# Fifth expert's home laid out like the merged branches, its first load split by token tile

## The edit

The home of place 4 (and 10, 16, 22, 28) gets another layout: w1/w3 takes the latent columns of `merged`, 8 runs of 2 KB a partition with 512 B between them, and the first half of w2 takes the context columns, 8 runs of 512 B, while the second half follows behind `merged` as one run of 4 KB. With this layout a token tile of `merged` is free once the output product has passed it, and the first load is cut along the tiles: the first half of w2 behind the context tile, then a quarter of w1/w3 (8 runs of 512 B a partition) behind each latent tile. Later loads of this home are whole for w1/w3 and in two pieces for w2. TensorE reads the home through strided views, and the last piece of w2 keeps its old place in the order. The whole diff:

```diff
@@ -160,7 +160,8 @@
 NBUF = 6
 
 W13_PIECES = [4 if 2 <= i < NBUF else 1 for i in range(len(STREAM))]
-W2_PIECES = [2 if 2 <= i < NBUF or i % NBUF == NBUF - 1 else 1 for i in range(len(STREAM))]
+SPREAD = 4
+W2_PIECES = [2 if 2 <= i < NBUF or i % NBUF in (SPREAD, NBUF - 1) else 1 for i in range(len(STREAM))]
 
 
 def pieces_until(pieces, i):
@@ -306,6 +307,8 @@
         first_hot = [r_ckv[:, D + P * t:D + P * (t + 1)] for t in range(LT)] + [r_qr[:, 0:P]]
         wexp = [[x[:, 0:W13], x[:, W13:EW]] for x in (r_a, r_c, r_w, r_ys, r_bv)]
         wexp.append([r_h[:, 0:W13], r_h[:, W13:W13 + D], r_ys[:, EW:EW + D]])
+        spread_w13 = merged[:, :, 0:NLAT]
+        spread_w2 = [merged[:, :, NLAT:NT], r_bv[:, KD * NT:KD * NT + D]]
         x_wexp = r_bv[:, 0:EW]
         x_rows = xg[:, (LAST - 1) % 2, :]
         slot_g2 = [sqbuf[:, 0:512], r_d[:, 2 * D:2 * D + 512]]
@@ -671,21 +674,30 @@
                 gate_unit(u)
 
             sp.wait_ge(s_oTd, 4)
-            def load_piece(i, dst, lo, hi, done):
+            def load_piece(i, dst, lo, hi, done, cut=None):
                 u, e = STREAM[i]
                 w = (a["w_e"][bass.ds(e_x, 1), :, lo:hi].rearrange("a p n -> (a p) n") if e is None
                      else a["w_e"][e, :, lo:hi])
-                sp.dma_start(dst, w).then_inc(done, 16)
+                if len(dst.shape) == 3:
+                    w = w.rearrange("p (k n) -> p k n", k=KD)
+                sp.dma_start(dst, w if cut is None else w[:, :, cut]).then_inc(done, 16)
+
+            def load_spread_w13(i, t=None):
+                cut = None if t is None else slice(t * P, (t + 1) * P)
+                load_piece(i, spread_w13 if t is None else spread_w13[:, :, cut], 0, W13, w13_loaded[SPREAD], cut)
 
             def load_w13(i, js=None):
+                if i % NBUF == SPREAD:
+                    load_spread_w13(i)
+                    return
                 n = W13 // W13_PIECES[i]
                 for j in range(W13_PIECES[i]) if js is None else js:
                     load_piece(i, wexp[i % NBUF][0][:, j * n:(j + 1) * n], j * n, (j + 1) * n, w13_loaded[i % NBUF])
 
-            def load_w2(i):
-                homes = wexp[i % NBUF][1:]
+            def load_w2(i, js=None):
+                homes = spread_w2 if i % NBUF == SPREAD else wexp[i % NBUF][1:]
                 n = 2 * D // W2_PIECES[i]
-                for j in range(W2_PIECES[i]):
+                for j in range(W2_PIECES[i]) if js is None else js:
                     dst = homes[j] if len(homes) == W2_PIECES[i] else homes[0][:, j * n:(j + 1) * n]
                     load_piece(i, dst, W13 + j * n, W13 + (j + 1) * n, w2_loaded[i % NBUF])
 
@@ -719,6 +731,10 @@
                     sp.wait_ge(s_x1d, 16 * t)
                     sp.wait_ge(s_ht, 2 * t)
                     load_w13(5, (t - 1,))
+                if t == 1:
+                    load_w2(4, (0,))
+                if t > 1:
+                    load_spread_w13(4, t - 2)
                 if t == LT:
                     break
                 if t == 0:
@@ -736,13 +752,13 @@
             sp.wait_ge(s_h2, TT)
             sp.dma_start(out["y"][tokens_of(TT - 1), :], x1[:, TT - 1, :]).then_inc(s_x1d, 16)
             load_w2(3)
-            load_w13(4)
+            load_spread_w13(4, LT - 1)
             sp.wait_ge(s_x1d, 16 * TT)
             sp.wait_ge(s_ht, 2 * TT)
             load_w2(5)
             sp.wait_ge(s_h2d, 16 * TT)
             sp.wait_ge(s_xT, 1)
-            load_w2(4)
+            load_w2(4, (1,))
 
             AFTER = [[i + NBUF for i in AT[u] if i + NBUF < len(STREAM)] for u in range(LAST + 1)]
             for u in range(LAST + 1):
@@ -1325,7 +1341,7 @@
 
                 for k in ks:
                     for lo, w, xT in halves:
-                        ins = mm(psum[lo:lo + C, slot, 0:2 * FE], xT[:, k, :], w[:, k * 2 * FE:(k + 1) * 2 * FE],
+                        ins = mm(psum[lo:lo + C, slot, 0:2 * FE], xT[:, k, :], w[:, k, :],
                                  start=(k == 0), stop=(k == KD - 1))
                 return ins
 
@@ -1341,19 +1357,28 @@
                     for f in range(2):
                         for lo, homes, hid in halves:
                             w = homes[f] if len(homes) == 2 else homes[0][:, f * D:(f + 1) * D]
+                            w = w[:, n * 4:(n + 1) * 4, :] if len(w.shape) == 3 else w[:, n * 512:(n + 1) * 512]
                             ins = mm(psum[lo:lo + C, slot, n * 512:(n + 1) * 512], hid[:, f, :],
-                                     w[:, n * 512:(n + 1) * 512], start=(f == 0), stop=(f == 1))
+                                     w, start=(f == 0), stop=(f == 1))
                 return ins
 
             def pair_T(p):
                 pe.wait_ge(xg_loaded[p % 2], 16 * (p // 2 + p % 2))
                 rows_T(xg[:, p % 2, :]).then_inc(s_xT, 1)
+
+            def first_of(i):
+
+                return spread_w13 if i % NBUF == SPREAD else view(wexp[i % NBUF][0], 0, KD, 2 * FE)
+
+            def second_of(i):
+
+                return spread_w2 if i % NBUF == SPREAD else wexp[i % NBUF][1:]
 
             def hidden_of(u):
                 for i in AT[u]:
                     pe.wait_ge(w13_loaded[i % NBUF], 16 * pieces_until(W13_PIECES, i))
                 pe.wait_ge(s_xTd, u + 1)
-                halves = [(lo, wexp[i % NBUF][0], xgT[u % 2][:, :, lo:lo + C]) for lo, i in zip((0, C), AT[u])]
+                halves = [(lo, first_of(i), xgT[u % 2][:, :, lo:lo + C]) for lo, i in zip((0, C), AT[u])]
                 hidden(H_SLOT[u % 2], halves, range(0, KD // 2))
                 if u:
                     pe.wait_ge(s_hid, u)
@@ -1396,7 +1421,7 @@
                 if u and u < LAST:
                     pe.wait_ge(s_yd, u)
                 pe.wait_ge(s_hT, u + 1)
-                project([(lo, wexp[i % NBUF][1:], hT[:, u % 2, :, lo:lo + C]) for lo, i in zip((0, C), AT[u])], Y_SLOT[u]) \
+                project([(lo, second_of(i), hT[:, u % 2, :, lo:lo + C]) for lo, i in zip((0, C), AT[u])], Y_SLOT[u]) \
                     .then_inc(s_Y, 1)
                 if u == 2:
                     pe.wait_ge(s_slot, 1)
@@ -1411,7 +1436,7 @@
                     rows_T(x_rows).then_inc(x_T, 1)
                     pe.wait_ge(x_Td, x)
                     pe.wait_ge(x_w, x * 16)
-                    hidden(1, [(0, x_wexp, x_xgT)]).then_inc(x_A, 1)
+                    hidden(1, [(0, view(x_wexp, 0, KD, 2 * FE), x_xgT)]).then_inc(x_A, 1)
                     pe.wait_ge(x_h, x)
                     hidden_T(1, x_gate).then_inc(x_hf, 1)
                     pe.wait_ge(x_hT, x)
```

## The computation

```python
    gates = jax.nn.sigmoid(h @ p['w_gate']).reshape(B, L, N_BRANCH, D_MODEL)
    out = jnp.sum(gates * br, axis=2) @ p['w_out']
...
    a = jnp.einsum('td,edf->tef', t, p['w1'])
    u = jnp.einsum('td,edf->tef', t, p['w3'])
    y = jnp.einsum('tef,efd->td', jax.nn.silu(a) * u * combine[:, :, None], p['w2'])
...
def trunk_layer(x, mod, p, lru_h0, ctx_ckv, ctx_kr):
    sh1, sc1, g1, sh2, sc2, g2 = mod
    h = rmsnorm(x, p['norm1_g']) * (1 + sc1) + sh1
    mix, ctx_state = token_mixing(h, p, lru_h0, ctx_ckv, ctx_kr)
    x = x + g1 * mix
    h = rmsnorm(x, p['norm2_g']) * (1 + sc2) + sh2
    x = x + g2 * hier_moe(h, p)
```

## The kernel as it stood

| | |
|---|---|
| time, median of 3 runs | 1055.48 us |
| lowest and highest | 1051.69 and 1057.08 us |
| span of the profiled execution | 1052.7 us |
| TensorE busy | 993.3 us (94%) |
| VectorE busy | 515.0 us (49%) |
| ScalarE, GpSimd busy | 233.0 us (22%), 265.0 us (25%) |
| moved by DMA | 193.65 MB in 37625 packets |
| granted TensorE clock | 0.9 or 0.8 of full speed in every slice |

### Profiler output for the unedited kernel

How to read it: one execution, slowest core, us unless ns; L and a number is a source line. 1 busy time by engine, 2 the same in 40 slices (tenths; PEclk the granted TensorE clock), 3 DMA queues, 4 the chain that set the end, 5 groups by cost and what they waited for, 6 DMA issues and landing times.

```text
span 1052.7 us, 11769 instructions
## 1 busy us (share of the span) xinstructions
PE 993.3 (94%) x4340; PEld 594.3 (56%) x4340; DVE 515.0 (49%) x1018; ACT 233.0 (22%) x464; POOL 265.0 (25%) x268
## 2 busy tenths in 40 slices
PE   8999999999999999999999999999999987878794
PEld 7666666655555677777777777745584332323231
DVE  3378652245645345667667555537673321321232
ACT  3223330124555311111111111112111111211111
POOL 0333310011530143444365334200010211211101
PEclk9999999999999999999999999999989998989899
DMA  9835356000000371221311411274378999999995
GB/s 369 321 138 208 120 198 232 1 6 2 1 1 1 101 290 50 64 87 50 101 50 61 167 63 61 79 277 163 119 295 354 321 402 402 396 427 400 403 408 171
DMA packets 37625, 193.65 MB, mean 184 GB/s; under 512 B 7658, under 2 KB 12458, under 8 KB 27712
## 3 DMA queue, kind: packets, MB, share of 16 engines
q1 hardware_dynamic: 32800, 182.31, 45.0%
q0 software_dynamic: 4624, 10.06, 3.9%
q10 hardware_dynamic: 144, 0.52, 0.1%
HBM read 185.50 MB, written 14.09 MB: 190 GB/s over the span
## 4 chain that ended last, share of the span: by engine, by line
PE 79%; DMA 12%; DVE 3%; issue 2%; ACT 2%; SPq 1%; POOL 0%; POOLq 0%; DVEq 0%; ACTq 0%
PE psum L1110 23%; PE psum L1144 7%; PE psum L867 7%; PE psum L1328 7%; PE psum L1186 7%; DMA r_bv<-in_w_e 4%; DMA r_w<-in_w_e 3%; PE psum L960 3%; PE psum L1344 3%; PE psum L1044 3%; PE psum L1060 2%; DMA consts<-in_consts 2%; DMA r_w<-h_scratch,tab 2%; PE psum L1071 2%; PE psum L989 2%
## 5 line engine op out<-in xcount | busy, mean ns | idle before, releaser
L1110 PE MATMUL psum<-r_h,r_w 128*128 128x320 f32 x512 | 143.6, 433 | 0.0
L2604 POOL TENSOR_TENSOR r_w<-r_w 128x512 f32<-128x512 f32 x64 | 84.7, 1331 | 221.6 <-PE psum L1110 154.3
L1110 PEld LDWEIGHTS psum<-r_h,r_w 128*128 128x128 f32 x512 | 97.1, 190 | 40.6 <-issue 0.3
L1110 PE MATMUL psum<-r_ys,r_w 128*128 128x320 f32 x384 | 111.2, 432 | 0.0
L1110 PEld LDWEIGHTS psum<-r_ys,r_w 128*128 128x128 f32 x384 | 73.0, 190 | 30.4
L1613 ACT ACTIVATE r_bv<-r_bv 128x320 f32<-128x320 f32 x64 | 30.1, 470 | 238.8 <-DVE r_bv L2141 238.8
L2632 POOL DMA_INDIRECT out_y<-r_bv,tab x17 | 26.8, 1577 | 203.1 <-DVE r_bv L2405 203.1
L1186 PE MATMUL psum<-r_w,r_bv 128*128 128x512 f32 x160 | 72.2, 597 | 0.0
L2150 DVE TENSOR_TENSOR r_t<-psum,r_t 128x320 f32<-128x320 f32 x112 | 52.3, 484 | 9.3 <-PE psum L1144 8.0
L2127 DVE SCALAR_TENSOR_TENSOR r_t<-r_bv,r_t 128x320 f32<-128x320 f32 x48 | 46.8, 974 | 1.3 <-ACT r_bv L1613 1.3
L2141 DVE TENSOR_TENSOR sqbuf<-psum,r_bv 128x320 f32<-128x320 f32 x32 | 15.7, 492 | 64.3 <-PE psum L1110 64.3
(11 more groups left out here) (461 smaller groups left out, 2018.4 us busy)
## 6 DMA issues: line engine op xcount, KB each, us to landing
r_a<-in_w_ada SPq DMA_DIRECT2D x8, 2048.0 KB, 8.5
r_w<-in_w_gate SPq DMA_DIRECT2D x32, 512.0 KB, 4.6
r_a<-in_w_e SPq DMA_DIRECT2D x6, 2048.0 KB, 32.3
r_c<-in_w_e SPq DMA_DIRECT2D x5, 2048.0 KB, 31.7
r_c<-in_w_e SPq DMA_DIRECT2D x8, 1024.0 KB, 34.6
r_w<-in_w_e SPq DMA_DIRECT2D x4, 2048.0 KB
r_ys<-in_w_e SPq DMA_DIRECT2D x4, 2048.0 KB, 36.9
r_bv<-in_w_e SPq DMA_DIRECT2D x4, 2048.0 KB
```

The costliest lines, as they stand in the source:

```text
L1110: ins = mm(gate_bank(u, n), w[:, k, :], x[:, k, :], start=(k == 0), stop=(k == HK - 1))
L2604: g.tensor_tensor(w_mix[n], x, y, op).then_inc(s_wm, 1)
```

## A guess before measuring

The prediction took the DMA bringing the experts' weights as the bound from about 810 us on. It summed 1055.5 - 1 (early load) + 7 (small packets) = 1061.5 us and predicted 1061 us, range 1052 to 1071.

## On the chip

The edit hardly moved the run time (+0.33%).

| | before | changed |
|---|---|---|
| time, median | 1051.82 us | 1056.52 us |
| ratio to before, 95% interval | | 1.0033 (1.0017 to 1.0050) |
| span of the profiled execution | 1052.7 us | 1056.2 us |
| TensorE busy | 993.3 us | 995.1 us |
| moved by DMA | 193.65 MB in 37625 packets | 193.65 MB in 49849 packets |

The change costs 0.33%, about 3.5 us (1.8 to 5.3). The same bytes go in 12224 more packets.

The account below looks back on a forecast made before the run.

Parts of the forecast that it names:

- the packet term: Four reloads of home 4 in the DMA-bound stretch: 1920 more packets each at 36 ns, 17 us, taken at 40%, 7 us.
- what bounds the stretch: From about 810 us the DMA bringing the experts' weights bounds; the hardware queue fills 86.8% from 770 to 1030 us.
- The 1 us of gain: Moving 2.1 MB into the output product, 5.2 us of transfer, mostly lengthens the DMA gap; 1 us taken as gain.
- the base: Time of the kernel before, from which the forecast started: 1055.5 us.
- TensorE's strided reads: TensorE reading home 4 through strided views was put at no cost.

## Review

### Why the prediction was right on the mechanism and wrong on the size

The prediction was that 5 us of transfer moved into the output product would bring 1 us, that the four later loads of the home would cost 7 us in small packets, and that the time would be 1061 us. Measured was 1.0033 of the kernel before (1.0017 to 1.0050), 3.5 us more. The step that failed is the packet term, booked at 7 us: by runs that measured it alone it is about 3 us.

**The main cause.** The kernel got slower because home 4 (the memory that the merged branches leave to the fifth expert and four later ones) is loaded again four times with 1920 more packets each, in a stretch where the DMA engines are the bound. With the new layout alone, and the first load where it had been, the kernel took 1.0021 (1.0006 to 1.0036) of before, and 3.8 us more by the profiles from the first load into a freed home to the end; the whole change took 3.5 us more by the same measure. With the early load alone and the later loads in their old rows the ratio was 1.0006 (0.9988 to 1.0023). Between 840 and 1020 us the engines were full in every one of these kernels; they moved 405 GB/s before and with the early load alone, 397 with the change, 393 with the layout alone.

**Right: what bounds the stretch, and that the early load is worth next to nothing.** The first batch of loads ended at about 795 us before, and the next load waits for TensorE to free a home, at 795.10 us. In the changed kernel the batch ends at about 791 us and the next load goes out at 795.07. The 2.1 MB are gone from the batch, and the DMA idles instead: these are lines by stretch of the changed kernel (us, busy time of the engines, clock, DMA share, GB/s).

```profile
790.00:792.00 2.00, 2.00 (x12) 0.71 (x10) 1.79 (x7) 0.00 (x0) 0.00 (x0) 1.00 0.30 109
792.00:794.00 2.00, 2.00 (x12) 0.57 (x9) 1.93 (x5) 0.00 (x0) 0.00 (x0) 1.00 0.00 0
794.00:796.00 2.00, 2.00 (x15) 1.18 (x12) 1.21 (x2) 0.00 (x0) 0.00 (x0) 1.00 0.00 0
```

Over 790 to 798 us the share was 1.03 and 0.74 before and is 0.15 and 0.51 now: (0.88 + 0.23) x 4 us = 4.4 us more idle DMA, of 5.2 us of transfer moved away. The 1 us of gain that was booked did not show, and is too small to be excluded: with the early load alone the interval reaches from 1.3 us of gain to 2.4 us of loss, and the changed kernel and the one with the layout alone differ by 0.3 us from the freed home on. The Trainium skill, Perfetto Trace Analysis, DMA Optimizations, says that splitting transfers may let the whole finish sooner if the DMA engines are generally idle. Here they were idle where the pieces went, and the piece behind them still waited for something else.

**Wrong: the size of the packet term.** The prediction fitted 36 ns a packet to three stretches of different load, took 40% of it, and got 7 us. Two kernels in which many more packets are small measured the term itself: w1/w3 of 25 loads in runs of 2 KB cost 7.2 us for 22800 packets more (5.1 ns each, on one of 16 engines), half of w2 of 27 loads in runs of 512 B cost 11.3 us for 27936 (6.5 ns). For home 4 that makes 4 x (896 x 5.1 + 1024 x 6.5) ns / 16 = 2.8 us. This agrees with 2.2 us for the layout alone and with the 3.5 us of the change within their intervals.

The single packets of the traces show where the 36 ns came from. In the hardware queue between 840 and 1020 us, in the kernel before and in the changed one, the median packet took 27 ns at 512 B, 84 ns at 2 KB, 159 ns at 4 KB, 309 ns at 8 KB and 611 ns at 16 KB. These times lie on one line, 37.6 ns a KB and 9 ns fixed. In the sparse stretch at 500 to 600 us of the kernel before the median of a 4 KB packet is 159 ns as well, but some packets take far longer there and the mean is 207 ns, against 160 ns in the full stretch. At 109 to 120 us the mean at 16 KB is 884 ns, against a median of 611. The fit went by means, and so took the slow packets of sparse stretches for a fixed part. At 9 ns the 7680 packets more are 4.3 us of all 16 engines, an estimate and the most that this fixed part could cost; the two kernels with the many small packets paid 5.1 and 6.5 of these 9 ns.

The Trainium skill, Perfetto Trace Analysis, DMA Optimizations, says that small DMAs, under 2 KB, have significant overhead per transfer; here the sign agrees, but the overhead was small, and the 2 KB runs paid it as well. By the Trainium skill, DMA: Bandwidth & Descriptors, Specifications, line rate needs transfers of at least 512 B. Here packets of just 512 B ran below it: 16 engines at 27 ns each would carry 303 GB/s, and 429 GB/s at 611 ns for 16 KB, so the measurement decides.

**Also wrong: the base.** The forecast added 5.5 us to a median of 1055.48 us from three runs; other sets of runs of the kernel before gave 1051.82 and 1054.33. Beside 1051.82 us, the median of the set that the result is measured in, 1061 us was 9 us more; the measured step was 3.5. A median of three runs can't carry a step of half a per cent. A ratio over eleven runs of each kernel still left an interval 3.5 us wide.

**Held SyncE looks like a symptom.** In the changed kernel SyncE stood up to 25.8 us at an issue of home 4, and the chain that ended last charges 7% to its queue, 1% before. But the DMA share stayed at 1.02, and with the packets spread over all loads at 1.04. There the longest hold was 12 and 13 us, half of the change's, and the cost two and three times as large. So SyncE waits behind a full queue, and what it holds back would have waited in the queue. The time from issue to landing says the same. These are the DMA issues of 770 to 1030 us in the kernel before, then in the changed kernel (KB each, median us to landing):

```profile
r_a<-in_w_e SPq DMA_DIRECT2D x5, 2048.0 KB, 38.5
...
r_c<-in_w_e SPq DMA_DIRECT2D x7, 1024.0 KB, 35.3
```

```profile
r_a<-in_w_e SPq DMA_DIRECT2D x5, 2048.0 KB, 24.5
...
r_c<-in_w_e SPq DMA_DIRECT2D x7, 1024.0 KB, 22.5
```

The wait moved from inside the queue to ahead of it. The holds taken together do grow with the packets (about 96 us between 840 and 1030 us in the kernel before, 155 in the changed one, 167 and 186 in those two). That SyncE's hold costs nothing at all was not tried by itself; what the packets cost leaves little room for it.

**TensorE's strided reads** were put at no cost, and rightly: the median product that reads home 4 stayed at 592 ns.

### What to carry to other kernels

Before a load is moved earlier, look at what releases the load behind it: if that is a buffer that another engine frees, and the queue already runs dry there, the moved time turns into idle DMA. A layout that serves one early load is paid for by every later load of that buffer, so price all of them. Price a packet in a full queue, by a kernel with many more of them there or by the median time of a packet of that size, and not from the mean busy time of a queue in bursts.

### What the hardware showed that was not expected

- More packets in the queue hold the issuing engine: issues on SyncE took at most 10.3 us before and up to 25.8 us with home 4 in small runs, while the engines stayed full and landing came earlier after the issue (38.5 us before, 24.5 after). Runs of 2 KB and of 512 B can't be told apart in their cost per packet, 5.1 ns (3.6 to 6.5) and 6.5 ns (4.1 to 8.8).
- All that precedes the experts ended 3 us earlier in some executions than in others, with the same code: w_out was first issued at 677.2 us in the profiles of before and of the change, and between 673.9 and 674.3 us in the other four. The granted TensorE clock accounts for it. In the profiles of before and of the change it was 0.50, the 1.2 GHz level, from about 27.3 to 30.7 us and from 276.4 to 279.8 us, with TensorE at work; in the other four it stayed at 1.00, the 2.4 GHz level, there. TensorE was mostly idle just ahead of both falls (0.12 us busy in 26 to 27 us, 0.15 us in 275 to 276 us, kernel before), but it was idle for most of 26 to 27 us in the four whose clock stayed up too (0.16 to 0.39 us busy). Half speed over 6.8 us is 3.4 us lost. (The profile's clock row shows a 9 for 90% or more: over the first 677 us the mean was 0.99 in these two and 1.00 in the four.) What made it fall stays open. The run times follow the clock as well: of 29 runs of the kernel before, the fastest, 1051.35 us, had a mean clock of 0.981 and the slowest, 1058.06 us, 0.971. This scatter is as large as the effect studied here, so spans are compared from a fixed event on.
